# Loading and scaling the output weights during the last mixer rounds of a hybrid decoder layer on Trainium2

## The diff under test

Four stages for `wo_f` in place of two, laid over `tri_h`, `Rhi` and both `Mb`, which now lie side by side. Load 0 waits for the last `decay_input` (`v_rhi`), load 1 for the last segment matmuls, loads 2 and 3 for the last matmuls from `Mb`, loads 4 to 7 for scalings 0 to 3. ScalarE scales blocks 0 and 1 at the end of round 16, 2, 3 and 4 in round 17, and 5 to 7 after the copy of the SSD state. TensorE transposes that state ahead of the last unit. The first half of `wo_b` is issued at the end of round 15. The small state goes through a buffer of its own, `scst`, laid over `lst_b` and `tri_b`, and SP waits for its landing only at the end of the output stage, but for the landing of the SSD state ahead of issuing it. Five semaphores are dropped and others used in their place.

```diff
@@ class Sbuf
-        at_stage0 = top["at"]
+        at_stage = top["at"]
+        self.tri_h = put("tri_h", [128, 128, 16], BF16)
         self.Rhi = put("Rhi", [128, 2048], BF16)
-        at_stage1 = top["at"]
+        self.Mb = ring("Mb", 2, [128, 2048], BF16)
+        at_stage_end = top["at"]
...
-        top["at"] = at_stage0
-        self.wo_f = ring("wo_f", 2, [128, 1024], F32)
+        top["at"] = at_stage
+        self.wo_f = ring("wo_f", 4, [128, 1024], F32)
@@ sync_program
-    e.wait_ge(s.p_seg, 2 * NCH)
-    e.wait_ge(s.p_y1, NCH)
-    e.wait_ge(s.p_st, 2 * NCH)
     for k in range(8):
-        if k >= 2:
-            e.wait_ge(s.a_wo, k - 1)
-        e.dma_start(out=b.wo_f[k % 2][:], in_=d.w_out_t[:, k, :]).then_inc(s.d_wof[k % 2], 16)
+        if k == 0:
+            e.wait_ge(s.v_rhi, NCH)
+        elif k == 1:
+            e.wait_ge(s.p_seg, 2 * NCH)
+        elif k == 2:
+            e.wait_ge(s.p_y1, NCH)
+        elif k >= 4:
+            e.wait_ge(s.a_wo, k - 3)
+        e.dma_start(out=b.wo_f[k % 4][:], in_=d.w_out_t[:, k, :]).then_inc(s.d_wof[k % 4], 16)
     e.wait_ge(s.a_fin, 1)
     e.dma_start(out=d.ssm_p.rearrange("(j q) n -> q j n", q=128),
                 in_=b.t1[:].rearrange("p (j n) -> p j n", j=8)).then_inc(s.d_fin, 16)
+    e.wait_ge(s.d_fin, 16)
     e.wait_ge(s.a_fin, 2)
-    e.dma_start(out=d.sc_p.rearrange("r (m p) -> (r m) p", p=128), in_=b.th[0:16, 0:128]).then_inc(s.d_fin, 16)
-    e.wait_ge(s.d_fin, 32)
+    e.dma_start(out=d.sc_p.rearrange("r (m p) -> (r m) p", p=128), in_=b.scst[:]).then_inc(s.d_fin, 16)
     gate(e, s, 2)
...
     e.wait_ge(s.d_scs, 16)
+    e.wait_ge(s.d_fin, 32)
@@ pool_program
+        if r == NCH - 1:
+
+            e.wait_ge(s.p_cb, NCH)
+            e.dma_start(out=b.wo_b[:, 0:4, :], in_=d.w_out_t[:, 8:12, :]).then_inc(s.d_wob, 16)
         if r == NCH:
 
-            e.wait_ge(s.p_cb, NCH)
             e.wait_ge(s.p_y2, 2 * (NCH - 1))
-            for q in range(2):
-                e.dma_start(out=b.wo_b[:, 4 * q:4 * q + 4, :], in_=d.w_out_t[:, 8 + 4 * q:12 + 4 * q, :]).then_inc(s.d_wob, 16)
+            e.dma_start(out=b.wo_b[:, 4:8, :], in_=d.w_out_t[:, 12:16, :]).then_inc(s.d_wob, 16)
@@ tensor_program
+        if r == NCH + 1:
+            e.wait_ge(s.v_hT, 2 * NCH)
+            e.wait_ge(s.a_exp, 2 * NCH)
+            for j in range(8):
+                last = e.transpose(ps.SG[:, j * 128:(j + 1) * 128], b.hT[:, j * 128:(j + 1) * 128], b.ident_f[:])
+            last.then_inc(s.p_fin, 1)
         for k in ks[2:]:
             gate_c(k)
...
     gate_b(31)
-    e.wait_ge(s.v_hT, 2 * NCH)
-    e.wait_ge(s.a_exp, 2 * NCH)
-    for j in range(8):
-        last = e.transpose(ps.SG[:, j * 128:(j + 1) * 128], b.hT[:, j * 128:(j + 1) * 128], b.ident_f[:])
-    last.then_inc(s.p_fin, 1)
@@ scalar_program
+        if r == NCH + 1:
+            out_weights(2)
         if len(ks) >= 2:
             gate_c(ks[1])
...
             normed(t)
+        if r == NCH:
+            out_weights(0)
+            out_weights(1)
+        if r == NCH + 1:
+            out_weights(3)
         for k in ks[2:]:
             gate_c(k)
+            if r == NCH + 1:
+                out_weights(4)
             first_tap(k)
-    for k in range(8):
-        out_weights(k)
     e.wait_ge(s.p_fin, 1)
     e.wait_ge(s.a_yn, 2 * NCH)
     act(b.t1[:], ps.SG[:], AF.Copy, s.a_fin)
+    for k in range(5, 8):
+        out_weights(k)
     e.wait_ge(s.p_fin, 2)
-    e.wait_ge(s.v_gated, NCH)
-    act(b.th[0:16, 0:128], ps.Y1[0:16, 0:128], AF.Copy, s.a_fin)
+    act(b.scst[:], ps.Y1[0:16, 0:128], AF.Copy, s.a_fin)
```

More of the change, by code:

```diff
@@ L122, in __init__ @@
         self.ident_b = put("ident_b", [128, 128], BF16)
+        at_lst = top["at"]
         self.lst_b = put("lst_b", [128, 128], BF16)
         self.tri_b = put("tri_b", [128, 128], BF16)
+        at_mh = top["at"]
+        top["at"] = at_lst
+        self.scst = put("scst", [16, 128], F32)
+        assert top["at"] == at_mh
         self.mhalf = put("mhalf", [128, 4], F32)
@@ L225, in __init__ @@
         assert top["at"] == at_p4
-        top["at"] = at_stage0
-        self.wo_f = ring("wo_f", 2, [128, 1024], F32)
-        assert top["at"] == at_stage1 + 4096
+        top["at"] = at_stage
+        self.wo_f = ring("wo_f", 4, [128, 1024], F32)
+        assert top["at"] == at_stage_end
         top["at"] = at_xn
@@ L351, in __init__ @@
         self.p_smp, self.a_smp, self.v_stp = sem("p_smp"), sem("a_smp"), sem("v_stp")
-        self.d_wof, self.a_wo, self.d_wob = ring("d_wof", 2), sem("a_wo"), sem("d_wob")
+        self.d_wof, self.a_wo, self.d_wob = ring("d_wof", 4), sem("a_wo"), sem("d_wob")
         self.p_s4, self.a_s4 = sem("p_s4"), sem("a_s4")
@@ L542, in sync_program @@
         e.dma_start(out=d.xbc_s[:, 2, q * 512:(q + 1) * 512], in_=b.p2sx[q][:]).then_inc(s.d_p2sx, 16)
-    e.wait_ge(s.a_xst, 1)
+    e.wait_ge(s.a_sx, 4)
     e.dma_start(out=d.xbc_p.rearrange("r (m p) -> (r m) p", p=128), in_=b.xbst[:]).then_inc(s.d_pass, 16)
@@ L617, in sync_program @@
             e.wait_ge(s.v_yq, 16)
-            e.dma_start(out=d.scr_y, in_=b.y_q[:]).then_inc(s.d_scry, 16)
-            e.wait_ge(s.d_scry, 16)
-            e.dma_start(out=b.ys_tok[:], in_=d.scr_y.rearrange("(b q) r -> b (q r)", q=8)).then_inc(s.d_ys, 16)
+            e.dma_start(out=d.scr_y, in_=b.y_q[:]).then_inc(s.d_scr, 16)
+            e.wait_ge(s.d_scr, 16 * 7)
+            e.dma_start(out=b.ys_tok[:], in_=d.scr_y.rearrange("(b q) r -> b (q r)", q=8)).then_inc(s.d_q, 16)
     for j in range(2):
@@ L979, in tensor_program @@
     e.wait_ge(s.l_tail, 24)
-    e.transpose(bank[0:36, 0:128], b.tails[:].rearrange("p r m -> p (r m)"), b.ident_f[:]).then_inc(s.p_xst, 1)
+    e.transpose(bank[0:36, 0:128], b.tails[:].rearrange("p r m -> p (r m)"), b.ident_f[:]).then_inc(s.p_sx, 1)
     gate(e, s, 1)
@@ L1393, in scalar_program @@
             act(b.xs_T[:], b.p2sa[:], AF.Silu, s.a_xsT)
-    e.wait_ge(s.p_xst, 1)
-    act(b.xbst[:], front_bank(ps, ("st", 0))[0:36, 0:128], AF.Copy, s.a_xst)
+    e.wait_ge(s.p_sx, 4)
+    act(b.xbst[:], front_bank(ps, ("st", 0))[0:36, 0:128], AF.Copy, s.a_sx)
     gate(e, s, 1)
@@ L1465, in out_weights @@
             e.wait_ge(s.p_zs, 2)
-        e.wait_ge(s.d_wof[k % 2], 16 * (k // 2 + 1))
-        act(b.wo_a[:, k, :], b.wo_f[k % 2][:], AF.Identity, s.a_wo, scale=b.c_nssd[:, k:k + 1])
+        e.wait_ge(s.d_wof[k % 4], 16 * (k // 4 + 1))
+        act(b.wo_a[:, k, :], b.wo_f[k % 4][:], AF.Identity, s.a_wo, scale=b.c_nssd[:, k:k + 1])
     for r in range(NCH + 2):
@@ L1884, in sample_gated @@
         tmp = b.hq[0][0:NS, :]
-        e.wait_ge(s.d_ys, 16)
+        e.wait_ge(s.d_q, 16 * 5)
         e.wait_ge(s.v_yq, 16)
```

5 lines of the change are left out of this document (1 added, 4 removed).

## The computation

```python
proj = u @ w_in
z, xbc, dt_raw, g_b, g_c, h = jnp.split(proj, SPLITS, axis=-1)
...
y = y.reshape(bsz, l, D_SSD) * jax.nn.silu(z.astype(jnp.float32))
yg = y.reshape(bsz, l, SSD_GROUPS, D_SSD // SSD_GROUPS)
yg = yg * lax.rsqrt(jnp.mean(yg * yg, axis=-1, keepdims=True) + EPS)
y_ssd = (yg.reshape(bsz, l, D_SSD) * ssd_norm_w.astype(jnp.float32)).astype(u.dtype)
sc, new_sc_conv = causal_dwconv(g_c * h, st_sc_conv, sc_conv_w)
y_sc = g_b * sc
out = jnp.concatenate([y_ssd, y_sc], axis=-1) @ w_out
```

## Baseline

| | us |
|---|---|
| median of 3 timed runs | 1300.45 |
| lowest and highest of them | 1297.57, 1340.99 |
| profiled execution, its own time | 1296.4 |
| its span, slowest core (core 7) | 1295.3 |
| fastest core of it | 1285.7 |
| busy TensorE, VectorE, ScalarE, POOL on core 7 | 1053.6, 721.4, 548.6, 293.1 |

### Profiler output for the unedited kernel

How to read it: one execution, slowest core, us unless ns; L and a number is a source line. 1 busy time by engine, 2 the same in 40 slices (tenths; PEclk the granted TensorE clock), 3 DMA queues, 4 the chain that set the end, 5 groups by cost and what they waited for, 6 DMA issues and landing times.

```text
span 1295.3 us, 17817 instructions; the slowest of 8 cores (1285.7 to 1295.3 us)
## 1 busy us (share of the span) xinstructions
PE 1053.6 (81%) x5927; PEld 494.5 (38%) x5927; DVE 721.4 (56%) x736; ACT 548.6 (42%) x758; POOL 293.1 (23%) x345
## 2 busy tenths in 40 slices
PE   2788969788787979476996999999999970599995
PEld 2344424333333434233443444444444430244442
DVE  4796858887778787229994244444444460022222
ACT  3787845656565665322233444444444430011111
POOL 3441213434434343015562000000000000000000
PEclk9999979999999999887999999999999995799998
DMA  8741021010011011748883222222222207433222
GB/s 215 171 77 18 4 42 17 9 25 17 9 25 17 10 25 37 167 161 286 292 285 99 48 33 33 34 33 36 39 33 33 33 3 138 90 114 100 99 98 86
DMA packets 35728, 100.06 MB, mean 77 GB/s; under 512 B 5528, under 2 KB 7560, under 8 KB 34712
## 3 DMA queue, kind: packets, MB, share of 16 engines
q1 hardware_dynamic: 22248, 67.95, 16.1%
q0 software_dynamic: 13392, 30.97, 15.3%
HBM read 103.39 MB, written 26.92 MB: 101 GB/s over the span
## 4 chain that ended last, share of the span: by engine, by line
PE 43%; DVE 18%; DMA 13%; issue 10%; ACT 9%; POOL 3%; SPq 1%; DVEq 1%; ACTq 1%; POOLq 0%
PE p5ua L860 3%; PE p5ub L860 3%; PE p5uc L860 3%; PE p5gb L860 3%; PE p5gd L860 3%; PE p5ga L860 3%; PE p5ud L860 3%; DMA wd<-w_down_t 3%; PE p5gc L860 3%; ACT L1286 2%; PE Ra L860 2%; PE Rd L860 2%; DMA p6xc<-x_d 2%; PE Rb L860 2%; DMA p6xb<-x_d 2%
## 5 line engine op out<-in xcount | busy, mean ns | idle before, releaser
L1629 DVE SCALAR_TENSOR_TENSOR p5acca<-p5rawa,c_cwf,p5acca 128x2048 f32<-128x2048 f32 x22 | 51.7, 2351 | 111.7 <-ACT p5acca L1286 110.6
L1629 DVE SCALAR_TENSOR_TENSOR p5accb<-p5rawb,c_cwf,p5accb 128x2048 f32<-128x2048 f32 x22 | 51.7, 2352 | 83.2 <-ACT p5accb L1286 82.0
L1279 PE MATMUL p6ba<-wd,hff 128*128 128x512 bf16 (+1 forms) x198 | 46.5, 393 | 47.6 <-DMA wd<-w_down_t 47.0
L1286 ACT ACTIVATE p6ja<-p6ya 128x1024 bf16<-128x1024 f32 (+1 forms) x9 | 9.5, 1057 | 126.5 <-DVE p6ya L1626 126.5
L1286 ACT ACT_TABLE_LOAD x37 | 47.5, 1283 | 15.7 <-DMA p1xa<-xp 5.7
L754 POOL TENSOR_TENSOR xdd<-x_tok,dec_all 128x1024 bf16<-128x1024 bf16 x16 | 35.5, 2221 | 68.2 <-DVE x_tok L1623 68.2
L741 POOL TENSOR_TENSOR tD<-x_tok,c_d 128x1024 bf16<-128x1024 bf16 x16 | 30.4, 1901 | 84.5 <-PE Y L1087 82.1
L1279 PEld LDWEIGHTS p6ba<-wd,hff 128*128 128x128 bf16 (+1 forms) x198 | 19.5, 100 | 73.6 <-issue 52.1
L1629 DVE SCALAR_TENSOR_TENSOR acca<-u,c_cws,acca 128x512 f32<-128x512 f32 x32 | 45.5, 1422 | 3.0 <-ACT acca L1286 1.0
L1629 DVE SCALAR_TENSOR_TENSOR accb<-u,c_cws,accb 128x512 f32<-128x512 f32 x32 | 43.8, 1368 | 2.7 <-ACT accb L1286 1.0
L1279 PE MATMUL p6bb<-wd,hff 128*128 128x512 bf16 (+1 forms) x198 | 44.2, 379 | 0.0
(11 more groups left out here) (705 smaller groups left out, 2648.5 us busy)
## 6 DMA issues: line engine op xcount, KB each, us to landing
wd<-w_down_t POOLq DMA_DIRECT2D x5, 1024.0 KB, 24.5
ssm_s<-oba SPq DMA_DIRECT2D x8, 512.0 KB, 5.8
ssm_s<-obb SPq DMA_DIRECT2D x8, 512.0 KB, 5.3
y_p<-p6oa SPq DMA_DIRECT2D x8, 512.0 KB, 2.9
y_p<-p6ob SPq DMA_DIRECT2D x8, 512.0 KB, 3.0
p4xa<-xp SPq DMA_DIRECT2D x6, 512.0 KB, 5.1
x_d<-p4ya SPq DMA_DIRECT2D x6, 512.0 KB, 4.4
p6xa<-x_d SPq DMA_DIRECT2D x6, 512.0 KB, 4.5
```

What stands on the lines that cost most here:

```text
L1279: last = e.matmul(bank[0:n, :], lhsT=b.hff[:, k, c0:c0 + n], rhs=b.wd[:, k, hf * 512:(hf + 1) * 512], start=(k == 0), stop=(k == NFT - 1))
L1286: e.activation(out=out, in_=in_, func=func, **kw).then_inc(sem, 1)
L1629: e.scalar_tensor_tensor(out=out, in0=in0, scalar=scalar, in1=in1, op0=ALU.mult, op1=op1).then_inc(sem, 1)
```

## Forecast, written ahead of the run

The prediction took the seam between mixer and output stage for a chain of load latencies. Its terms, 18.6 + 1.8 - 1.0 + 0 + 0.7 = 20.1 us, gave 1276.3 against the profile; it named 1278, range 1268 to 1287.

## Measured

The edit saved 1.5% of the run time.

| | before | after |
|---|---|---|
| median, lowest to highest, us | 1300.45 (1297.57 to 1340.99, 5 runs) | 1280.72 (1275.42 to 1282.03, 5 runs) |
| profiled execution, its own time | 1296.4 | 1275.42 |
| span of the slowest and the fastest core | 1295.3, 1285.7 | 1274.1, 1265.2 |

The ratio of after to before is 0.9848, with a 95% interval of 0.9826 to 0.987: faster by 1.5%, inside the 2% that counted as "the same". Between the two profiled executions lie 21.0 us; the sum had 20.1. The 1340.99 is an execution in a slower state with a lower granted clock, into which some executions of every kernel fall; the ratio leaves such executions out.

What follows compares the result with a forecast made beforehand.

Steps and rivals of the forecast that it cites:

- The seam: From ScalarE's end of mixer work to TensorE's first next-stage transpose: 23.76 us now, 5.15 afterwards, so 18.6 us go.
- The tile: TensorE's 2.32 us wait for `wrbd` shrinks as two `wo_f` loads leave 4 us earlier: 1.8 us won, bounds 0 to 2.3.
- The transposes: The final state's eight transposes, now ahead of unit 31 and the last tap ScalarE's copy waits for: 1.0 us lost.
- The early scalings: Scalings 0 to 4 fall into ScalarE's idle time in the mixer: cost nothing, or 0.4 to 1.6 us once without slack.
- The clock: Transposes behind the gate run at 2.4 instead of 1.2 GHz after a shorter pause: 0.7 us won, bounds 0 to 1.5.
- Nothing is won or lost: POOL issuing half of `wo_b` one round earlier, at about 495, passes no tile load and holds nothing: zero.
- 522.5 at the latest by these rows, 5 us ahead of its use: `wo_f` load 4, released at about 516.5, lands within 6.0 us, ahead of scaling 4 at about 528.
- it would cost those 2.75 us: The small state store's landing leaves the path ahead of the gate; if its cover were gone, 2.75 us would be paid.
- It has the 3.4 us of the scalings and the small copy as cover: The final state's 512 KB store, awaited before the small one; at the poor end it takes 6.0 us, 2.6 more.
- part given back: Rival: weights moving beside tile loads, the store and scalings pushing TensorE leave some 12 of 20.1 us: 1286; chance 0.17.
- slower: Rival: scalings 2, 3 and 4 find loads missing and stop the mixer, 45 us against 20 won: 1321; chance 0.03.
- More than the sum: Rival: in the output stage `C_q`, behind six 512 KB loads, gets a less crowded stretch, 6 us more: 1272; chance 0.12.

Runs made afterwards that it cites:

- the second profile: Profile from running the unaltered changed kernel once more, as neighbour of another run; ratio to the kernel before 0.9832, mean seam 5.00 us.
- `wo_b` earlier still: Changed kernel with the second half of `wo_b` issued ahead of round 16's norm and last tile load; ratio to the kernel before 0.9848.
- a step further: Changed kernel with the SSD state's transposes ahead of unit 30 and its copy in round 17; ratio to the kernel before 0.9819, seam 4.67 us.

## Looking back

### Why the prediction was right, and which steps were not

The median, 1280.72, is in the forecast's own range (1274 to 1285), 2.7 us above the number named; by the profiled executions the sum of 20.1 stands against 21.0, and by the rows for which it has terms against 20.1. That the two agree so closely is in part luck, since a term that the sum left out (0.6 us of clock, below) and the difference of the mixer from run to run (some 0.4 us) nearly cancel.

- **The seam, 18.6:** 18.50 in the mean, 4.97 to 5.01 us on every core against 5.15. Undoing either half shows that both are needed: 15.90 without the early scalings, 9.73 without four stages.
- **The tile, 1.8 of 0 to 2.3:** 1.53 (2.82 to 1.29; 2.01 by the second profile, 0.81). The reason held: with both halves of `wo_b` together the tile lands as early, which leaves the two stage loads that went out earlier as the cause; and with two stages, where loads 2 and 3 aren't issued ahead of it at all, its wait is 0.57. It landed in 4.8 to 5.5 us, between the two bounds of 3.6 and 6.22. My mark of "below 1 us" was missed in the one profile and met in the other. The Trainium skill, page "DMA: Bandwidth & Descriptors", section "Issuing engines are not separate DMA queues", says that transfers of all issuing engines interleave on the same 16 DMA engines. The term of 0 that the prediction drew from it did not come, as loads 2 and 3 were over when the tile was issued. The trace agrees with the section one place further on, in the 10.8 us of load 4 beside POOL's `wo_b`.
- **The transposes, -1.0:** from the first product with `wrbd` to the end of `ssc` it was 12.32 us on five cores before, 13.18 after, and 12.31 with the transposes put back: 0.9.
- **The early scalings, 0:** this held. With all scalings behind the rounds the same stretch is 13.18 too. ScalarE's copy `x_tok` comes 0.4 us later, as read from the rows, and TensorE does not feel it.
- **Left out, the clock inside the mixer:** core 7 of the rows waited 2.32 us for the tile and kept its clock. Cores 2, 3 and 4 waited 3.30 to 3.78, and there the products behind ran at the lower level for a while. On core 3 of the kernel before:

```profile
521.75 2.81 PE L860 MATMUL Rd<-xnT,wrbd 128*128 128x512 bf16 x8 [3.55 <-DMA wrbd<-w_in_t]
```

The group took 2.81 us and not 1.89, and the stretch to the end of `ssc` took 13.78 to 13.99 on these three cores in place of 12.32. The change takes this away, 0.6 us in the mean of eight cores. In the kernel with `wo_b` earlier still it is back: waits of 3.49 to 4.08 on cores 0, 2 and 4, and stretches of 14.65 to 14.87 in place of 13.19. So the end of `ssc` moved by -1.53 (the wait), +0.86 (the transposes), -0.57 (the clock) and some +0.4 from run to run in the mixer ahead, which together are the measured -0.81.
- **The clock, 0.7 of 0 to 1.5:** the way to `BC_s` is 0.78 shorter in the mean, and 0.48 by the second profile. The size was right, the picture too simple. The transposes behind a pause of 1.4 to 1.5 us ran at the higher clock on all eight cores, but on cores 2, 4 and 7 the clock fell among them (0.60, 0.60, 0.64, 1.02, 1.01 on core 4), and in the second profile three cores had the lower level from the first group on (1.01 us). "Above 0.9 across the seam" was missed on cores 2 and 4 (0.83 in 540:550) and on core 7 (0.83 in 530:540). With the seams of 7.2 us and more of the variants the way to `BC_s` goes back to 2.9 us. The Trainium skill, page "TensorE: Matmul & The Clock Gate", section "The HAM clock gate (the "warmup" mystery)", says that an idle array falls to 1.2 GHz and gets 2.4 GHz back after work; the traces agree with that direction.
- **The stage moves as a whole:** 135.97 and 136.10 behind POOL's first product. POOL's first `oba` comes 20.5 us earlier (577.9 to 557.4, the sums of the table's first three rows).
- **Missed, "Nothing is won or lost"** (half of `wo_b` one round earlier). I looked only at what it passes in POOL's order, and not at the 512 KB loads that would share the DMA engines with it. Together the halves cost 2.24 us of the seam, so issuing one of them early won what the sum priced at 0. The sum held all the same, because the seam was priced without that delay.
- **Missed, "522.5 at the latest by these rows, 5 us ahead of its use"** (load 4). It took 10.8 us and had 2.3 us to spare. The 6.0 us of the earlier trace rows were those of a load issued ahead of the transfer with the cast; load 4 goes behind it. Moving that transfer away gave 5.8 us.
- **Missed, "it would cost those 2.75 us"** (the small store's landing). It costs 0.98: 2.75 was the price behind a large store.
- **A sign read on core 7's times:** "if the last weights are scaled after 538". On core 4 they are scaled at 540.36, but its mixer ends 5 us later. Counted from the end of `ssc` it is 3.0 us, where 538 allowed 5.4.
- **Too easy, "It has the 3.4 us of the scalings and the small copy as cover"** (the large store). It lands in 2.9 to 3.3 us, a tie, and took 6.3 when the halves were together, so this part of the poor end of the sum was a real place, and with the halves together the kernel is in it.

The rivals: part given back and slower did not come, though the run with two stages shows their mechanism inside the mixer, mostly hidden by slack that I had put too low. The stage followed. More than the sum needed its own edit.

### What to carry to other kernels

When a serial tail of loads and scalings is moved under other work, read the landing times of the transfers that will share the DMA engines at the new place; the times at the old place are too good once a large transfer stands ahead of them. A wait's price in the profile is that of its neighbours as well: price a landing from a row where the same neighbours run. After a hole is closed, look at the next stage's first dependency chain, as here `C_q` behind large loads: three issues put behind four small ones gave 3.2 us, and a step further on the seam 0.3.

### What the runs showed of the hardware

- Loads of 512 KB issued by SP while a 1 MB transfer issued ahead of them by POOL (with a cast from f32) was under way took 8.4 to 12.4 us (loads 4 and 5, all cores of both profiles of the changed kernel), 10.9 to 17.7 behind two of them, and 3.2 to 7.4 where none stood ahead. The transfer is slowed as well, 9.7 to 13.9 us where the half issued a round earlier took 7.6 to 9.1. The small tile load issued just ahead of the transfer took 3.8 to 5.5.
- The same store of 8 KB landed in 1.4 us alone and in 2.6 to 2.9 right behind a store of 512 KB.
- TensorE's transposes at the two levels of the granted clock, 1.2 and 2.4 GHz: groups of four took 1.01 and 0.60 us. Behind pauses of 1.1 to 1.8 us both levels were seen, the lower one on 10 of 48 cores. Behind pauses of 2.7 us and more it was the lower one on 39 of 40 cores (one took 0.60 behind 3.31). In the changed kernel TensorE had done only a single transpose ahead of such a pause, behind another pause of 1.0 to 1.1 us.
- In the middle of dense products a wait of 2.01 to 2.88 us left the clock where it was on six cores, and one of 3.30 to 4.08 lowered it on each of the six cores that had one, at a cost of 1.5 to 1.7 us.
